# Cached keys transposed and scored on TensorE, softmax on (head, sequence) rows, value pages four sequences at a time

## What was changed

The query is normalised in its transposed layout and written into `qz`, 32 columns for each sequence and chunk of two heads, zero but for two columns. TensorE transposes each key item (16 transposes of 128x128), ScalarE copies the result to SBUF (`kT`), and TensorE multiplies `qz` with it. The scores of all 64 (head, sequence) pairs accumulate as rows of one bank, 512 tokens wide, once for each half of the cache. Gates, block maxima, ranks and the exponentials with their sums are then made by rows. The probabilities are transposed back (8 transposes); a value item now holds the same page number of four sequences, and its four matmuls add into one bank for each group of four sequences over eight items. Two masks and eight small matmuls replace eight masks and eight folds. Division by the denominator moves behind the product with the values. The matmuls of the identity are taken out of all the stages of the middle, most of them from `att_turn`. `ORDER` is rebuilt: the projections are cut in single chunks (P), half key items (C) stand between them and between the stages of the delta rule; the prompt's attention heads (H) move behind the keys and stand among the value pages; the modulation's matmuls (A) and their transposes (B) are separate stages. The load of the delta states moves from the sync queue to GpSimd's, and the second half of the value pages' loads from ScalarE's queue to the sync queue.

```diff
-    ORDER = ("W1 W2 QS W7 K0 CEXT W8 K1 QSUM W9 K2 QNORM W10 CONV BA AB W3 DSUM K3 W4 DNORM KSUM K4 GN W5 "
-             "K5 GC KNORM GBC KR ROWS KK W6 K6 TI VR L1 K7 KROW W0 K8 M1 VROW L2 K9 M2 TAILS L3 S K10 M3 A4 "
-             "H0 K11 L4 M4 H1 A5 H2 L5 K12 M5 A6 H3 K13 H4 L6 K14 M6 POOL H5 UA A7 K15 H6 UB UC H7 UD A8 HE OWN "
-             "A9 DMAX DEXP V0 XA V1 XB V2 XC V3 XD V4 MX V5 V6 MW0 V7 VE MD MW1").split()
+    ORDER = ("P2 P3 P4 P5 CEXT P14 QS P15 QX CV0 BA AB AX P16 C0 QSUM P17 C1 AC AD CV1 P18 C2 QNORM GN P19 C3 GC CV2 "
+             "GBC P20 C4 CG P21 C5 DSUM P6 C6 P7 C7 DNORM P8 C8 GB ROWS P9 C9 KSUM KK P10 C10 KNORM TI P11 C11 L1 C12 KR "
+             "P12 M1 C13 P13 L2 C14 KROW VR C15 M2 P0 C16 VROW L3 E0 C17 P1 M3 C18 TAILS C19 L4 A4 C20 M4 C21 B4 A5 L5 "
+             "C22 C23 M5 B5 C24 A6 L6 C25 C26 M6 B6 C27 C28 UA C29 C30 UB A7 C31 UC GE E1 B7 POOL UD S OWN H0 RK H1 PT V0 H2 "
+             "A8 V1 DEN H3 V2 B8 XA H4 V3 V4 H5 XB V5 H6 V6 V7 XC VM0 H7 V8 ZG HE V9 A9 V10 XD V11 B9 MX V12 V13 MW0 "
+             "V14 V15 VM1 VE MD MW1").split()
...
+            def key_turn(m):
+
+                n, half = divmod(m, 2)
+                slot = arrived(pe, ("k", n)).rearrange("p (k n) -> p k n", k=PGI)
+                for c in (2 * half, 2 * half + 1):
+                    b = opened(f"kT{n}_{c}", 2 + c % 2)
+                    for k in range(PGI):
+                        last = pe.transpose(b[:, k * P:(k + 1) * P], slot[:, k, c * P:(c + 1) * P], ident[:, :])
+                    closed(last, f"kT{n}_{c}")
+                if half:
+                    read_by(f"kT{n}_{AC - 1}", ("k", n))
+                elif n:
+                    key_scores(n - 1)
+
+            def key_scores(n):
...
+                for c in range(AC):
+                    last = mm(bank[1][32 * c:32 * c + 32, :], qz[:, c, 32 * q:32 * q + 32], kT[n % 2][:, c, :],
+                              q == 0, q == NS - 1)
...
             def att_turn(h):
                 b = opened(f"PT{h}", h % 2)
-                for _ in range((14, 8, 2, 16, 4, 4, 18, 6)[h]):
-                    mm(b[:, 0:P], ident[:, :], ident[:, :])
                 pe.wait_ge(sem("probs"), h + 1)
...
+            def prob_turns():
+                for hf in range(HALVES):
+                    pe.wait_ge(sem("p_exp"), PPB * (hf + 1))
+                    b = opened(f"pT{hf}", 4 + hf)
+                    for k in range(PGI):
+                        last = pe.transpose(b[:, k * P:(k + 1) * P], sc[:, hf, k * P:(k + 1) * P], ident[:, :])
+                    closed(last, f"pT{hf}")
...
+            def page_values(n):
+
+                u, pg = divmod(n, NPG)
...
+                slot = arrived(pe, ("v", n)).rearrange("p (k n) -> p k n", k=PGI)
+                for k in range(PGI):
+                    last = mm(bank[6 + u][32 * k:32 * k + 32, :], pP[:, u, pg, :], slot[:, k, :], pg == 0, pg == NPG - 1)
...
-            def k_item(q, hf):
-
-                slot = arrived(v, ("k", (q, hf)))
...
-                ins = tt(prod[:, :].rearrange("p (k n) -> p k n", k=PGI), slot.rearrange("p (k n) -> p k n", k=PGI),
-                         bc(qb[:, q % 2:q % 2 + 1, :], [P, PGI, AW]), ALU.mult)
...
-                ins = v.tensor_reduce(s_all[:, o:o + PGI * H], prod[:, :].rearrange("p (g d) -> p g d", d=HD), AX, ALU.add)
...
+            def take_scores(hf):
+
+                b = full(v, f"sc{hf}")
+                freed(v.tensor_copy(sc[:, hf, :], b[:, :]), f"sc{hf}")
...
+                v.tensor_reduce(gate[:, here], blocks, AX, ALU.add)
+                step(v.tensor_reduce(bmax[:, here], blocks, AX, ALU.max))
...
+            def ranks(_):
...
+                tt(cmp[:, :, 0:NB], beside, across, ALU.is_gt)
+                step(tt(cmp[:, :, NB:2 * NB], beside, across, ALU.is_ge))
+                step(tt(cmp[:, :, :], cmp[:, :, :], lu[:, :, :], ALU.mult))
+                step(v.tensor_reduce(rank[:, 0, :], cmp[:, :, :], AX, ALU.add))
...
+            def key_take(m):
+
+                n, half = divmod(m, 2)
+                if n >= 2:
+                    a.wait_ge(*scored_at[n - 2])
+                for c in (2 * half, 2 * half + 1):
+                    b = full(a, f"kT{n}_{c}")
+                    freed(a.activation(kT[n % 2][:, c, :], b[:, :], ACT.Copy), f"kT{n}_{c}")
...
             def page_exps(_):
                 a.wait_ge(sem("shifted"), 1)
-                a.activation(sm64[:, 3, :, :], sm64[:, 3, :, :], ACT.Exp, scale=SCALE)
-                inc(a.activation(w_b, w_b, ACT.Exp, scale=SCALE), "exp8")
+                for n in range(NB):
+                    hf, at = divmod(n * MOBA_BLOCK, 512)
+                    own = sc[:, hf, at:at + MOBA_BLOCK]
+                    inc(a.activation(own, own, ACT.Exp, bias=bias4[:, n:n + 1], scale=SCALE, accum_out=den5[:, n:n + 1]), "p_exp")
```

More of the change, by code:

```diff
@@ L175, in build @@
         headsum = tmp("headsum", [P, AC, 2 * AC])
-        selc = tmp("selc", [P, NS, 32])
+        sel4 = tmp("sel4", [P, QUAD])
+        pick = tmp("pick", [P, 2, AC * NS])
+        both = tmp("both", [P, AC * NS])
+        side = tmp("side", [P, 2])
+        lu = tmp("lu", [P, NB, 2 * NB])
+        oz = tmp("oz", [P, AC, 32])
+        perm = tmp("perm", [P, 2, 32])
         dm8 = tmp("dm8", [P, H])
@@ L245, in build, with load_pages @@
         before = {it: stream[n - RING] for n, it in enumerate(stream) if n >= RING}
[L247 to L251, removed]
+        def load_pages(eng, item):
+            kind, n = item
+            rest = [n % NS * NPG + n // NS * PGI + k if kind == "k" else (n // NPG * QUAD + k) * NPG + n % NPG
+                    for k in range(PGI)]
+            pages = [eng.value_load(table[0:1, e:e + 1], min_val=0, max_val=NPHYS - 1) for e in rest]
             if item in before:
@@ L254, in load_pages @@
             s = place[item][0]
-            for k, page in zip(part, pages):
+            for k, page in enumerate(pages):
                 eng.dma_start(ring[:, s, k * AW:(k + 1) * AW],
@@ L423, in query_spread @@
                 closed(last, "q8n")
[L425 to L448, removed]
@@ L450, in head_sums, with project @@
-            def head_sums(name, ready, src, b_, awake=0):
-                keep_awake(b_, awake)
+            def project(j):
+                slot = arrived(pe, ("win", j // 2)).rearrange("p (k n) -> p k n", k=DC)
+                b = opened(f"proj{j}", j % 2 if ORDER.index(("P", j)) < SCORED else 0)
+                for k in range(DC):
+                    if j == proj_order[0]:
+                        pe.wait_ge(sem("h1"), k + 1)
+                    last = mm(b[:, 0:NT], slot[:, k, j % 2 * P:j % 2 * P + P], hT[:, k, :], k == 0, k == DC - 1)
+                closed(last, f"proj{j}")
+                if j % 2:
+                    read_by(f"proj{j}", ("win", j // 2))
@@ new lines, in key_scores @@
+            def key_scores(n):
+                hf, q = divmod(n, NS)
+                if n == 0:
+                    pe.wait_ge(sem("qz_made"), 2)
+                for c in (AC - 2, AC - 1):
+                    pe.wait_ge(bank_free[2 + c % 2], frees_at(f"kT{n}_{c}"))
+                if q == 0:
+                    opened(f"sc{hf}", 1)
+                for c in range(AC):
+                    last = mm(bank[1][32 * c:32 * c + 32, :], qz[:, c, 32 * q:32 * q + 32], kT[n % 2][:, c, :],
+                              q == 0, q == NS - 1)
+                if q == NS - 1:
+                    closed(last, f"sc{hf}")
+                    scored_at[n] = (bank_full[1], filled[f"sc{hf}"][1])
+                else:
+                    last.then_inc(sem("scored"), 1)
+                    scored_at[n] = (sem("scored"), n - hf + 1)
@@ L745, in own_scores @@
[L745 to L755, removed]
@@ L774, in page_values @@
[L774 to L789, removed]
@@ new lines, in own_scores @@
+                b = opened("own", 3)
+                for c in range(AC):
+                    last = mm(b[32 * c:32 * c + 32, 0:1], oz[:, c, :], ones[:, 0:1])
+                closed(last, "own")
+            def prob_turns():
[5 more added lines that the diff above has]
+                    closed(last, f"pT{hf}")
@@ new lines, in denominators @@
+            def denominators():
+                pe.wait_ge(sem("den_made"), 1)
+                b = opened("dpv", 4)
+                for u in range(2):
+                    for k in range(QUAD):
+                        mm(b[32 * k:32 * k + 32, u:u + 1], perm[:, u, :], soft[:, 2:3])
+                closed(mm(b[:, 8:8 + AC * NS], ownw[:, :, :].rearrange("p w d -> p (w d)"), both[:, :]), "dpv")
+            def page_values(n):
+                u, pg = divmod(n, NPG)
+                if n == 0:
+                    pe.wait_ge(sem("p_ready"), 2)
+                if pg == 0:
+                    opened(f"pv{u}", 6 + u)
+                slot = arrived(pe, ("v", n)).rearrange("p (k n) -> p k n", k=PGI)
+                for k in range(PGI):
```

(113 more changed lines are left out.)

314 lines of the change are left out of this document (101 added, 213 removed).

## The computation

```python
kb = k_all.reshape(B, nbk, 256, H, hd)                # 4 past blocks of 256 cached keys, and the own one
gate = q . mean(kb over its 256 keys)                 # a past block's gate
sel = top_k(gate over past blocks, 3)                 # 3 of the 4 past blocks; the own block always
s = (q . k) * hd ** -0.5, masked to selected blocks   # one row of scores for each (sequence, head)
p = softmax(s)
o = p . v
# sizes: D_MODEL 1024, SEQ 256, DEC_BATCH 8, PAST_LEN 1024, PAGE_SIZE 128, ATT_HEADS 8, HEAD_DIM 64,
# IN_COLS 2824, D_FF 2816; the new token's position is 1024, in a block of its own
```

## The kernel as it stood

| | before |
|---|---|
| runs of the kernel | 588.2 us median (585.84 to 588.38, 3 runs) |
| span of the profiled execution | 584.9 us |
| TensorE busy (share) | 532.5 us (91%) |
| VectorE busy | 350.0 us (60%) |
| ScalarE busy | 164.3 us (28%) |
| GpSimd busy | 53.7 us (9%) |
| moved by DMA | 116.53 MB, mean 199 GB/s |

### Profiler output for the unedited kernel

The page is one execution under the profiler, slowest core; times in us unless marked ns, Lnnn a source line. Parts: engine busy times, 40 slices in busy tenths (PEclk is TensorE's granted clock), DMA queues, the critical chain, the costliest instruction groups (busy, mean ns, idle before and its releaser), DMA issues.

```text
span 584.9 us, 10245 instructions
## 1 busy us (share of the span) xinstructions
PE 532.5 (91%) x3943; PEld 444.8 (76%) x3943; DVE 350.0 (60%) x550; ACT 164.3 (28%) x233; POOL 53.7 (9%) x125
## 2 busy tenths in 40 slices
PE   6889999897897979898789679999999999999996
PEld 4567776674787767775554139989999999999996
DVE  3632479476997878954744537486655665545441
ACT  3201112611122132211000215364434343433430
POOL 6800000000107500000101000000000000000000
PEclk9989998996999899999977989999999999999999
DMA  9897585285077458633639999595756464555201
GB/s 295 234 340 252 144 268 199 73 215 198 20 264 261 163 171 288 210 130 113 227 142 334 350 356 288 191 288 180 247 162 207 149 212 151 174 168 178 79 11 38
DMA packets 98920, 116.53 MB, mean 199 GB/s; under 512 B 6302, under 2 KB 81263, under 8 KB 98855
## 3 DMA queue, kind: packets, MB, share of 16 engines
q1 hardware_dynamic: 93218, 104.42, 55.5%
q10 hardware_dynamic: 3908, 7.42, 3.6%
q0 software_dynamic: 1744, 4.04, 2.5%
HBM read 113.04 MB, written 2.99 MB: 198 GB/s over the span
## 4 chain that ended last, share of the span: by engine, by line
PE 65%; DVE 23%; DMA 5%; ACT 3%; issue 2%; ACTq 1%; DVEq 0%
PE bank L336 62%; DVE prod L942 5%; DVE s_all L1062 5%; DVE mats L942 3%; DMA ring<-in_ada_w_dram 2%; DVE BTP L942 2%; DMA ring<-in_cache_v_dram 1%; DVE cv L1170 1%; DMA x_nat<-in_x_sample_dram 1%; PE bank L382 1%; DVE rbc L1349 1%; PE bank L373 1%; PE bank L544 1%; DVE w_ab L942 0%; DVE cv L1172 0%
## 5 line engine op out<-in xcount | busy, mean ns | idle before, releaser
L336 PE MATMUL bank<-a_hi,w_part 128*128 128x264 f32 x832 | 152.1, 284 | 0.7 <-DVE a_lo L1507 0.7
L942 DVE TENSOR_TENSOR w_part<-ring,w_part 128x2048 fp32r<-128x2048 f32 (+1 forms) x38 | 84.8, 2235 | 83.7 <-ACT w_part L1750 83.7
L336 PEld LDWEIGHTS bank<-a_hi,w_part 128*128 128x128 f32 x832 | 128.7, 188 | 1.0 <-issue 0.9
L336 PE MATMUL bank<-a_lo,w_part 128*128 128x264 f32 x416 | 117.9, 283 | 0.0
L1750 ACT ACTIVATE w_part<-ring 128x2048 fp32r<-128x2048 f32 (+1 forms) x38 | 70.9, 1871 | 84.2 <-PE bank L336 75.1
L336 PE MATMUL bank<-hT,ring 128*128 128x264 f32 x352 | 83.2, 395 | 1.8 <-ACT proj L1597 1.8
L336 PEld LDWEIGHTS bank<-hT,ring 128*128 128x128 f32 x352 | 66.9, 193 | 15.6 <-issue 4.2
L336 PEld LDWEIGHTS bank<-a_lo,w_part 128*128 128x128 f32 x416 | 78.4, 188 | 0.1
L336 PE MATMUL bank<-hid_hi,w_part 128*128 128x264 f32 x352 | 64.9, 285 | 0.0
L336 PEld LDWEIGHTS bank<-hid_hi,w_part 128*128 128x128 f32 x352 | 54.5, 188 | 0.1
L336 PEld LDWEIGHTS bank<-ident 128*128 128x128 f32 x344 | 43.8, 206 | 9.3 <-issue 5.6
(11 more groups left out here) (333 smaller groups left out, 572.4 us busy)
## 6 DMA issues: line engine op xcount, KB each, us to landing
ring<-in_ada_w_dram SPq DMA_DIRECT2D x24, 1024.0 KB, 7.6
ring<-in_cache_k_dram SPq DMA_DIRECT2D x64, 256.0 KB, 3.6
ring<-in_w_in_dram SPq DMA_DIRECT2D x11, 1024.0 KB, 5.4
ring<-in_w_gate_dram SPq DMA_DIRECT2D x11, 1024.0 KB, 5.3
ring<-in_w_up_dram SPq DMA_DIRECT2D x11, 1024.0 KB, 5.3
ring<-in_cache_v_dram SPq DMA_DIRECT2D x40, 256.0 KB, 3.9
ring<-in_w_down_dram SPq DMA_DIRECT2D x8, 1024.0 KB, 5.1
ring<-in_cache_v_dram ACTq DMA_DIRECT2D x24, 256.0 KB, 4.3
```

Source lines behind the costliest of these rows:

```text
L336: return pe.matmul(out, lhsT, rhs, start=start, stop=stop, skip_group_check=True)
L942: return v.tensor_tensor(out, a, b_, op)
```

## A guess before measuring

TensorE and VectorE were taken to share the limit from 60 to 350 us. 57 us of chain and about 20 us of softmax and value stretch go, 42 us of TensorE work comes, partly in idle time: 36 us less, 552 us, range 528 to 582.

## Timing with the edit

Run time went up by 2.8%.

The kernel after takes 602.1 us (median of 4 runs, 599.8 to 605.4) against 588.3 us (585.8 to 589.0): 14 us slower. On another chip the unchanged kernel gave 1.028 (1.020 to 1.036). The profiled execution takes 599.8 us.

The account below looks back on a forecast made before the run.

Parts of the forecast that it names:

- the 36 us of gain that were forecast: Whole kernel: net gain expected after all terms, 36 us less, giving 552 us.
- 57 us of the chain of waits are the keys' on VectorE, and go: Middle, 60 to 350 us: the keys' VectorE products and reductions leave the chain of waits, 57 us, about 10% of the span.
- TensorE takes on 42 us, part of it in idle time: Middle: transposes (34 us) and score matmuls (8 us) add 42 us to TensorE, part of it filling idle time.
- The price of one transpose: Key items on TensorE: 0.13 us for each of 256 transposes, 34 us in all.
- The score matmuls: Key items on TensorE: 64 matmuls at the value matmuls' rate of 0.12 us, 8 us in all.
- Some 130 identity matmuls go, 17 us: Middle: about 130 identity matmuls nobody reads leave TensorE at 0.13 us each, 17 us less work.
- The value pages spread over the heads, so most of the 55 us are hidden: From 295 to 350 us: value pages spread over the prompt's attention, so most of the 55 us stretch overlaps other work.
- the shorter softmax: Softmax stretch: VectorE's score work falls to 6 us from 11.3; with the value stretch, about 20 us go.
- The rival named in the forecast: Middle: TensorE's 42 us come in full, plus 30 us of waits, 606 us; chance of slower by over 0.5%: 0.11.

## Review

### Why the prediction was wrong

Two windows are compared here: the key stage, from the first projection to the end of the last key item's work, and the late stretch, from there to the output projection. Differences between changed kernels are taken from their ratios to the kernel before on the same chip.

**Main cause.** The change moves the keys of the cached attention from VectorE to TensorE, in a stage in which TensorE was already busy for 90% of the time (200.5 of 221.6 us), identity matmuls included. What VectorE gives back is small, and TensorE takes about as much. With the kernel before's key work on VectorE cut to a quarter, 50 us less of VectorE in that stage, the kernel took 571.6 us against 587.1: 15.5 us. With the key transposes of the kernel after cut to a quarter, the ratio to the kernel before fell from 1.028 to 1.0025, which is 15 us. Scaled up to the whole of each, that is some 23 us back and some 20 us spent (estimates: 15.5 x 73/50 and 15 x 4/3), with the score matmuls on top. So the two about cancel, and the 36 us of gain that were forecast aren't there. The key stage of the kernel after takes 217 to 221 us where the kernel before's takes 222, though six of the prompt's eight attention heads have left it; and the late stretch, which now holds all eight, takes 106 to 112 us where it took 89. In the two profiled executions the kernel after is 14.9 us longer: 23.2 more in the late stretch, less 4.2 in the key stage and 3.8 ahead of it. That is where the loss lies; how the late stretch came to it is shown in part only (see the end of this section).

**"57 us of the chain of waits are the keys' on VectorE, and go": the step that failed.** The chain named these instructions truly, but they were links that TensorE's work stood right behind. With 50 of their 73 us gone the kernel took 15.5 us less, so all of them are worth some 23 us. A share of the chain bounds what removal can bring; it doesn't say how much. The other rows told it: TensorE was busy for 253 of the 290 us from 60 to 350 us. The forecast quoted that number and didn't use it as a bound.

**"TensorE takes on 42 us, part of it in idle time."** The price of one transpose was right: 0.13 us forecast, 34 us for all, and 34.5 us busy measured. But most of it did not fall in idle time: with 192 of the 256 transposes left out TensorE was busy for 20 us less in the key stage (204.1 to 184.3 us), and the kernel was 15 us faster. The score matmuls were mis-sized: forecast at 8 us, they keep TensorE busy for 16.9 us. A float32 matmul leaves two records in the trace (128 for the 64 score matmuls, where the 256 transposes leave 256), and the forecast divided by records. So TensorE took on 51 us and not 42. What the score matmuls cost in time the runs don't show, since with narrower ones, over 128 of the 512 tokens and a quarter of the transposes, the clock fell as well and the kernel took 596.1 us against 584.4 (ratio 1.020), where the wide ones, with as few transposes, had 1.0025.

**"Some 130 identity matmuls go, 17 us": wrong in sign for the kernel before.** They were booked as a gain, and by records too, at half their price. Identity matmuls are the ones whose results nobody reads. With 88 of them taken out and nothing else changed the kernel before got slower by 12 us (ratio 1.0207; medians 601.9 and 587.1 us), with the granted clock from 215 to 280 us at 0.77 in place of 1.00, that is part of the time at 1.2 GHz in place of 2.4. By the Trainium skill, "TensorE: Matmul & The Clock Gate", Part 1, "the default state is throttled, and activity releases the throttle"; the trace agrees: with those matmuls the same stretch ran at 1.00. To leave them out isn't what slows the kernel after, though. There the same 88 put back raised the late stretch's clock from 0.66 and 0.73 (two traces) to 0.79 and the ratio from 1.028 to 1.0414, 8 us. Their counts fitted the waits of the old order. In the new one value pages and other work already stand there: ahead of the fourth and the seventh head 3.8 and 4.3 us of identity matmuls filled waits of 0.8 and 1.0 us.

**"The value pages spread over the heads, so most of the 55 us are hidden."** The forecast booked some 20 us of gain for this and the shorter softmax. The pages did spread, but the heads that hide them were moved out of the key stage for it, and the late stretch grew by 17 to 23 us. That stretch ran with TensorE waiting in between, busy for 82 of 112 us, at a granted clock of 0.50 from 266 to 286 us and 0.66 over all. What the order alone costs wasn't tried.

**Left out of the forecast: who issues the loads.** The change lists them and the forecast had no term for them. All page loads of the late stretch are on the sync queue, which needs 4.3 us for each item of 1 MB from 334 us on: 244 GB/s (1.05 MB over 4.3 us), and TensorE waits 1.7 to 3.5 us for each of the last items. The larger wait comes behind them. The output projection's first weights are loaded by the same queue after the last page, VectorE splits them before it masks the last values, and TensorE waits 6.0 us for that mask. With half of the later value items' pages on ScalarE's queue again this wait was 0.9 us, and the late stretch was 5.6 us shorter (97.9 against 103.5 us, both with a quarter of the transposes) and 4.6 us shorter (101.5 against 106.1 us, both with all of them). TensorE's waits for value pages stayed at 11 to 12 us in all. In totals the same edit moved the ratio from 1.028 to 1.0125, but with an interval up to 1.0264, so its size rests on the traces. The Trainium skill, "DMA: Bandwidth & Descriptors", Rules for kernel authors, says that spreading DMAs over the issuing engines brings no bandwidth and "only saves sequencer issue time"; here it was that time that set the rate of the last page loads, 4.3 us for 1 MB.

**The rival named in the forecast** (slower, 606 us: TensorE's 42 us in full, and 30 us of waits for banks and for ScalarE's copies) was right in direction and in that TensorE's work is paid for. Its waits didn't come: in the key stage TensorE sat idle for 13 us in all (217.4 less 204.1), some 6 of them for ScalarE's copies, where the kernel before had 21. So that it lies within 4 us of the measured 602 is in part luck.

**Open:** how the late stretch's 17 to 23 us divide between the order of the heads, the fallen clock and TensorE's own work there. The queue's part is about 5 us. Neither the old order with the keys on TensorE nor the late stretch at a clock of 1.00 was run.

### What to carry to other kernels

Where two engines are both busy for most of a stage, halve each engine's work in turn before moving work from one to the other: here 50 us of VectorE's work on the keys were worth 15.5 us, and three quarters of the transposes that replaced it 15 us. An order list carries with it the fillers and the load queues that were fitted to it; when the order is rebuilt, count anew the filler matmuls at each wait and the issue time of each queue in the stretch in which the loads are dense.

### What the runs showed of the hardware

- Less work on TensorE can be slower. With score matmuls of 128 columns in place of 512, and a quarter of the key transposes in both kernels, TensorE was busy for 185.0 us in the key stage against 184.3, at a granted clock of 0.94 against 0.99, and the kernel's ratio was 1.020 against 1.0025. The stage's clocks are from one trace each; over whole launches they were 0.899 to 0.925 and 0.920 to 0.950, on two chips.
- 88 float32 matmuls of the identity, some 21 us of TensorE at full clock (176 records at 0.12 us), are worth 12 us in the kernel before and cost 8 us in the kernel after.
- A 1 MB item of four pages whose addresses come from a table takes the sync queue 4.3 us: four loads at 0.33 us, and the reading of four page numbers at 0.28 and 0.15 us each, with the gaps between them. The weights whose load stood behind such items in the queue came late: the wait that this led to fell from 5.9 to 0.9 us with half of the pages on a second queue.
